# Two memory value chunks computed in three split terms, with the memory rows split too and the cached memory loads moved behind them

## What was changed

The chunks 1 and 2 of the memory values are split as the attention's chunks are: each takes two slots of the ring, ScalarE copies the high half, VectorE subtracts for the low half. The memory rows MR (128 x 2048) are split as well, into MH (by ScalarE) and ML (by VectorE); these two tiles lie where CMK and CMV lie, so both loads now wait until chunk 2 has been used. The plain matmuls of the two chunks become three float32r terms. The load of H is issued before the value pages in place of after them.

```diff
--- before.py
+++ after.py
@@ -54,7 +54,7 @@
 AT = {c: i for i, c in enumerate(STREAM)}
 NCHUNK = len(STREAM)
 SLOTS = 8
-SPLIT = ("k", "v")
+SPLIT = [("k", 0), ("k", 1), ("v", 0), ("v", 1), ("xv", 1), ("xv", 2)]
 
 
 LOADS = []
@@ -75,7 +75,7 @@
         units[at] += c[0] not in ("kp", "vp")
         raw[c], lands[c] = at, 16 * units[at]
         at = (at + 1) % SLOTS
-        if c[0] in SPLIT:
+        if c in SPLIT:
             before[c, "hi"] = held[at]
             held[at] = c
             hi[c] = at
@@ -84,7 +84,7 @@
 
 
 RAW_SLOT, HI_SLOT, HELD_BY, LANDED = ring()
-NSPLIT = {c: n for n, c in enumerate(c for c in STREAM if c[0] in SPLIT)}
+NSPLIT = {("k", 0): 0, ("k", 1): 1, ("v", 0): 2, ("v", 1): 3, "mem": 4, ("xv", 1): 5, ("xv", 2): 6}
 
 
 VCOL, _n = {}, 0
@@ -170,6 +170,8 @@
         H = at("H", [P, KT, TOK], F32, RX + 8448)
         CMK = at("CMK", [P, KT, NMEM], F32, RX + 16384)
         CMV = at("CMV", [P, 2, D], F32, RX + 24576)
+        MH = at("MH", [P, KT, NMEM], F32R, RX + 16384)
+        ML = at("ML", [P, KT, NMEM], F32R, RX + 24576)
         PB = [at(f"PB{i}", [P, 2, WIN], F32, RX + 32768 + 8192 * i) for i in range(2)]
         WT = at("WT", [P, 8, P], F32, RX + 49152)
         VM = at("VM", [P, 2, D], F32, RX + 53248)
@@ -443,6 +445,8 @@
             pool.wait_ge(v_ok, 10)
             store(io["v"][P:TOK], VDL[:, :])
 
+            pool.wait_ge(chunk_done, AT["v", 1] + 1)
+            pool.dma_start(H[:, :, :], io["own"]).then_inc(h_in, 16)
             for n in range(4):
                 slot = RAW_SLOT["vp", n]
                 if n == 3:
@@ -451,8 +455,7 @@
                 pool.indirect_dma_start(RAW[slot][:, :], None, io["cache_v"],
                                         bass.IndirectOffsetOnAxis(ap=IDX[:, PAGES + n:PAGES + n + 1], axis=0)).then_inc(vp_in[n], 16)
 
-            pool.wait_ge(chunk_done, AT["v", 1] + 1)
-            pool.dma_start(H[:, :, :], io["own"]).then_inc(h_in, 16)
+            pool.wait_ge(chunk_done, AT["xv", 2] + 1)
             pool.dma_start(CMK[:, :, :].rearrange("p k n -> p (k n)"), io["cache_mem_k"]).then_inc(cm_in, 16)
             pool.dma_start(CMV[:, :, :], io["cache_mem_v"]).then_inc(cv_in, 16)
             pool.wait_ge(dpv_done, 1)
@@ -584,10 +587,12 @@
                     act.wait_ge(c_scaled, 2)
                     for c in range(CT):
                         act.activation(CC[:, c, :], CC[:, c, :], ACT.Silu, scale=vec("ln_g", c), bias=vec("ln_b", c)).then_inc(c_silu, 1)
+            copy(MH[:, :, :], MR[:, :, :]).then_inc(w_hi, 1)
             weights_taken(0, 0)
             head_exp(1, 0)
             head_exp(1, 1)
             weights_taken(1, 1)
+            split("xv", 1)
 
             act.wait_ge(d_step, 6)
             act.wait_ge(w_turned, 1)
@@ -598,6 +603,7 @@
             act.wait_ge(d_exp, 2)
             copy(SDN[:, DS:2 * DS], SDN[:, 0:DS]).then_inc(d_exp, 1)
             values_taken(0)
+            split("xv", 2)
             head_exp(2, 0)
             head_exp(2, 1)
             values_taken(1)
@@ -919,6 +925,8 @@
             head_max(1, 0)
             head_max(1, 1)
             head_weights(1)
+            dve.wait_ge(w_hi, NSPLIT["mem"] + 1)
+            dve.tensor_tensor(ML[:, :, :], MR[:, :, :], MH[:, :, :].bitcast(F32), ALU.subtract).then_inc(w_lo, 1)
 
             dve.wait_ge(kp_used, 4)
             dve.tensor_tensor(PS[:, 3, 512 - P:512], PS[:, 3, 512 - P:512], SDB[:, 0:P], ALU.add).then_inc(d_step, 1)
@@ -1310,6 +1320,18 @@
                 if n < 8:
                     x.then_inc(v_done, 1)
 
+            def memory_values_split(c, blocks=(0, 1)):
+
+                hi, lo = halves_of("xv", c)
+                for a in blocks:
+                    toks = slice(P * a, P * a + P)
+                    for k in range(KT):
+                        cols = slice(256 * k, 256 * k + 256)
+                        x = three(PS[:, 7, 256 * a:256 * a + 256], MH[:, k, toks], ML[:, k, toks], hi[:, cols], lo[:, cols],
+                                  k == 0, k == KT - 1)
+                    if a == 1:
+                        x.then_inc(chunk_done, 1)
+
             def memory_values(c, blocks=(0, 1)):
                 w = chunk_of("xv", c)
                 for a in blocks:
@@ -1381,14 +1403,14 @@
             memory_values(0, (1,))
             scores(2)
             pe.wait_ge(vm_ok, 1)
-            memory_values(1)
+            memory_values_split(1)
             scores(3)
             pe.wait_ge(d_step, 3)
             turn_weights(2)
             pe.wait_ge(vm_ok, 2)
-            memory_values(2, (0,))
+            memory_values_split(2, (0,))
             values(2)
-            memory_values(2, (1,))
+            memory_values_split(2, (1,))
 
             pe.wait_ge(p_done, 2 * NH)
             pe.wait_ge(d_exp, 3)
```

## The computation

```python
def mem_kv(mem, w_xk, w_xv):              # mem (1, 256, 1024), w_xk and w_xv (1024, 1024)
    B, M, _ = mem.shape
    return ((mem @ w_xk).reshape(B, M, N_X_HEADS, X_HEAD_DIM),
            (mem @ w_xv).reshape(B, M, N_X_HEADS, X_HEAD_DIM))

def trunk_layer(h, attn_fn, conv_prev, mem_k, mem_v, lam_init, lw):
    xn = rms_norm(h, n_mix_pre)
    u = xn @ w_in                         # q, k, v, and the two halves of the gated convolution
    ...
    att = rms_norm(attn_fn(q, k, v), subln_g) * (1.0 - lam_init)
    conv, conv_state = conv_branch(glu, conv_prev, dw_w, dw_b, ln_g, ln_b)
    merged = jnp.concatenate([att.reshape(B, T, ATT_WIDTH) * beta_att, conv * beta_conv], axis=-1)
    h = h + rms_norm(merged @ w_out, n_mix_post)
    h = h + rms_norm(cross_attention(rms_norm(h, n_x_pre), mem_k, mem_v, w_xq, w_xo), n_x_post)
    xf = rms_norm(h, n_ffn_pre)
    f = (jax.nn.silu(xf @ w_gate) * (xf @ w_up)) @ w_down
    return h + rms_norm(f, n_ffn_post), k, v, conv_state
# prompt: mem_k, mem_v = mem_kv(mem_prompt, ...); decoded sequences: cache_mem_k, cache_mem_v
```

## The kernel as it stood

| | |
|---|---|
| time, median of 3 runs | 426.45 us (426.38 to 427.7) |
| time of the profiled execution | 426.08 us |
| span of its cores, first to last instruction | 412.9 to 423.8 us |
| granted TensorE clock, mean of a core | 0.989 to 0.998 |
| TensorE matmuls busy (the page's core) | 396.0 us, 94% |
| VectorE, ScalarE, GpSimd busy | 42%, 24%, 12% |
| chain of waits, by engine | PE 87%, DMA 5%, DVE 4%, ACT 3% |
| bytes moved by DMA | 85.74 MB, mean 202 GB/s |
| memory values, plain float32 (L1319) | 29.1 us busy, 128 records |
| cached memory keys and values | 1024.0 KB each, landing 25.7 and 28.8 us after issue |

### One profiled run, no edit

How to read it: one execution, slowest core, us unless ns; L and a number is a source line. 1 busy time by engine, 2 the same in 40 slices (tenths; PEclk the granted TensorE clock), 3 DMA queues, 4 the chain that set the end, 5 groups by cost and what they waited for, 6 DMA issues and landing times.

```text
span 423.5 us, 6621 instructions; the slowest of 8 cores (412.9 to 423.8 us)
## 1 busy us (share of the span) xinstructions
PE 396.0 (94%) x2873; PEld 359.8 (85%) x2873; DVE 176.5 (42%) x404; ACT 100.5 (24%) x179; POOL 50.8 (12%) x57
## 2 busy tenths in 40 slices
PE   2499999999999999999999989898999999999993
PEld 2388999999978887767799979687999999999993
DVE  0008979398489313645502381505631211111104
ACT  0125771010200115715354030431130000020000
POOL 1000000100279830160001000000000000000001
PEclk9979999999999999999999999999999999999999
DMA  7999950800350440749999956328589988998001
GB/s 156 253 312 336 344 205 1 299 0 2 101 190 22 126 123 2 260 170 321 330 355 341 368 176 252 116 93 303 180 265 292 292 293 289 296 298 287 2 0 51
DMA packets 15145, 85.74 MB, mean 202 GB/s; under 512 B 2111, under 2 KB 2771, under 8 KB 6412
## 3 DMA queue, kind: packets, MB, share of 16 engines
q1 hardware_dynamic: 11088, 70.94, 49.5%
q0 software_dynamic: 2928, 12.84, 9.3%
q10 hardware_dynamic: 1100, 1.55, 1.7%
HBM read 83.56 MB, written 1.74 MB: 201 GB/s over the span
## 4 chain that ended last, share of the span: by engine, by line
PE 87%; DMA 5%; DVE 4%; ACT 3%; issue 1%; ACTq 0%; DVEq 0%
PE PS L1549 18%; PE PS L1563 9%; PE PS L1420 9%; PE PS L1179 5%; PE PS L1319 5%; DMA RAW<-in_weights 5%; PE PS L1202 4%; PE PS L1147 4%; PE PS L1149 4%; PE PS L1148 4%; PE PS L1302 4%; PE PS L1304 4%; PE PS L1303 3%; PE PS L1262 2%; PE PS L1211 2%; PE PS L1334 1%
## 5 line engine op out<-in xcount | busy, mean ns | idle before, releaser
L1549 PE MATMUL PS<-HX,RAW 128*128 128x132 f32 x704 | 80.4, 277 | 1.8 <-DVE HX L1024 1.6
L1549 PEld LDWEIGHTS PS<-HX,RAW 128*128 128x128 f32 x704 | 79.6, 190 | 2.5 <-issue 1.7
L1420 PE MATMUL PS<-HX,RAW 128*128 128x132 f32 x384 | 44.5, 277 | 1.2 <-DVE HX L1008 0.8
L1420 PEld LDWEIGHTS PS<-HX,RAW 128*128 128x128 f32 x384 | 43.7, 190 | 2.1 <-issue 2.0
L1563 PE MATMUL PS<-HID,RAW 128*128 128x132 f32 x352 | 39.8, 276 | 0.0
L1563 PEld LDWEIGHTS PS<-HID,RAW 128*128 128x128 f32 x352 | 39.7, 190 | 0.0
L831 DVE SCALAR_TENSOR_TENSOR CY<-GLU,VECS,CY 128x162 f32<-128x162 f32 x120 | 36.1, 378 | 0.0
L1147 PE MATMUL PS<-XLH,WH 128*128 128x344 f32 x96 | 31.6, 329 | 0.0
L435 POOL DMA_INDIRECT RAW<-in_cache_k,IDX x16 | 30.3, 1894 | 4.9 <-issue 4.9
L1149 PE MATMUL PS<-XLH,WL 128*128 128x344 f32 x96 | 30.8, 321 | 0.0
L1148 PE MATMUL PS<-XLH,WH 128*128 128x344 f32 x96 | 30.8, 321 | 0.0
(11 more groups left out here) (261 smaller groups left out, 524.6 us busy)
## 6 DMA issues: line engine op xcount, KB each, us to landing
RAW<-in_weights SPq DMA_DIRECT2D x62, 1024.0 KB, 5.6
X<-in_x SPq DMA_DIRECT2D x8, 529.0 KB, 25.9
RAW<-in_weights ACTq DMA_DIRECT2D x4, 256.0 KB, 10.5
MR<-in_mem SPq DMA_DIRECT2D x4, 256.0 KB, 9.3
CMK<-in_cache_mem_k POOLq DMA_DIRECT2D x1, 1024.0 KB, 25.7
CMV<-in_cache_mem_v POOLq DMA_DIRECT2D x1, 1024.0 KB, 28.8
H<-in_own POOLq DMA_DIRECT2D x1, 528.0 KB, 23.8
BIAST<-bias_rows POOLq DMA_DIRECT2D x1, 512.0 KB, 9.7
```

Source lines behind the costliest of these rows:

```text
L1420: x = pe.matmul(PS[:, (0 if a else 4) + n, 0:TOK], w[:, cols], HX[:, k, :], start=(i % 2 == 0 and j == 0), stop=(i % 2 == 1 and j == 3))
L1549: x = pe.matmul(PS[:, GU_BANK[f % 4] + n, 0:TOK], w[:, cols], HX[:, k, :], start=(k == 0), stop=(k == KT - 1))
```

## A guess before measuring

The prediction took TensorE to bound the stretch where the change acts. Its terms, 2.6 us less for the matmuls and 0.3 us of waiting, summed to 2.3 us less: 424.2 us, between 422.9 and 426.3, with a 0.68 chance of faster.

## On the chip

Run time went down by 0.77%.

The kernel after takes 425.23 us (median of 14 runs) and the kernel before, run beside it, 428.1 us. These medians hold some executions of a slower state with a lower granted clock on one die, which the ratio leaves out: it is 0.9923, with a 95% interval of 0.9904 to 0.9943, so it is faster by 0.57 to 0.96%, or 2.4 to 4.1 us. The kernel before was at 426.45 us in the three runs that the prediction started from, so the ratio, not the difference from 426.45 us, is the result. The profiled execution took 424.77 us, with spans of 412.1 to 422.9 us.

What follows compares the result with a forecast made beforehand.

Steps and rivals of the forecast that it cites:

- The pace at 256 columns: TensorE, memory value chunks 1 and 2: a float32r matmul over 256 columns takes 0.119 us, from a line through two wider ones.
- The rival: Chunks 1 and 2: pace stays at 0.157 us, the chunks take 15.1 us, time 427.8 us; chance of slower 0.09.
- the matmul term: TensorE, memory value chunks 1 and 2: from 14.1 us to 11.5 us, 2.6 us less.
- The new side: The two chunks after the change: 48 float32r matmuls each, 5.7 us a chunk, 11.5 us for both.
- The old side: The two chunks before the change: 7.17 us a chunk, 3.62 us half a chunk, taken as 14.1 us for both.
- VectorE's third subtraction: Chunk 2's, 2.28 us, between head 2's weights and head 3's maximum: may end just after TensorE is ready; 0.3 us allowed.
- Loads and ring: Ring loses two slots, first output chunks load later, 2 MB cached memory starts behind chunk 2: needed late enough, nothing counted.
- the sum: Whole kernel: 2.6 us less from the matmuls, 0.3 us of waiting against it, so 2.3 us less.

## Looking back

### Why the prediction was right in its direction and its main term, and what it missed

The main cause of the measured gain is the pace of the two memory value chunks on TensorE. Before, they took 7.11 + 3.46 + 3.46 = 14.03 us of plain float32; after, 5.94 + 2.95 + 2.95 = 11.84 us of float32r, in blocks that TensorE runs without gaps. With the plain matmuls put back and everything else of the change kept, the blocks were 7.17 and 3.62 us long again (with the ends of their last matmuls), as before the change, and the stretch from head 0's scores to the first output matmul went from 54.2 to 54.3 us back to 56.3 to 56.4 us on cores without waits. This shows 2.07 us of the gain; the ratio stands for 2.4 to 4.1 us, and where the rest comes from is open.

- **The pace at 256 columns.** The forecast drew a line through the paces of two other float32r matmuls, 0.157 us at 344 columns and 0.231 us at 512, and took 0.119 us from it (the line itself gives 0.118 us); measured 0.120 us. The rival, that the pace stays at 0.157 us, would have made the two chunks 15.1 us; it did not happen. A weight load's record is 0.19 us long in these chunks, and a matmul still starts every 0.120 us, so the loads overlap the matmuls at 256 columns too.
- **The size of the matmul term.** 2.6 us were forecast, and the pace gave 2.30 us. The new side was right: 11.5 us forecast, 96 x 0.120 = 11.52 us measured. The old side was too long. The forecast put it at 14.1 us, somewhat under the 14.41 us of the blocks' durations, but the 64 plain steps of 0.216 us make 13.82 us. Most of the difference is the 0.2 us by which the first and last steps of chunk 1 beside the scores are longer; the split chunk has them too, so they were not there to save.
- **VectorE's third subtraction.** The forecast allowed 0.3 us of waiting for the low half of chunk 2, and some 0.25 us was measured: on all eight cores TensorE starts the chunk 0.14 to 0.15 us behind the end of the subtraction, 0.14 to 0.18 us later behind the turn of the weights than before, and its first step is 0.07 us longer. With the plain matmuls put back the subtraction ended before TensorE came to the chunk, and this wait was gone. The low half of chunk 1 did fall into idle time, as forecast: it is ready 2.0 to 2.1 us ahead. Together the stretch shrinks by 2.07 us against the forecast 2.3 us.
- **Loads and ring.** That the later output chunks and the 2 MB of cached memory cost nothing held: no wait for an output chunk, the cached memory landed within 18.7 us, and the loads moved alone gave a ratio of 1.0025 (0.9991 to 1.0058).
- **What the sum lacked.** 2.07 us are 0.48% of 428.1 us, and the measured gain is 0.57 to 0.96%. The forecast read one core's trace. On four other cores of that same execution a small VectorE addition for the decoded tokens started 0.9 to 1.8 us later behind the instruction ahead of it than on the other cores, which held TensorE for 0.67 to 1.6 us ahead of head 2's scores; after the change no core shows more than 0.3 us of it. This can fill the difference where such a core is the slowest, but it was not shown to do so in the timed runs. Its cause stays open: the moved loads alone left it (1.3 to 1.5 us on the other die's cores), and two small VectorE instructions put ahead of it in the kernel before left 0.5 to 0.9 us. With the plain matmuls back but the splits and loads kept, it was gone but for 0.2 us on one core, so the shorter matmuls are not what removes it. The three traced kernels with the splits (the kernel after, with the plain matmuls back, and with one subtraction later) show little of it, at most 0.5 us, and the three without them show 0.5 to 1.8 us on one die each; the splits without the moved loads were not run. The ratio with the plain matmuls back, 0.9980 (0.9943 to 1.0016), leaves room for a gain of this kind and for none.

That the predicted time of 424.2 us lies only 1.0 us under the measured median is in part luck: the kernel before took 428.1 us beside it in place of 426.45 us, the gain was larger than the forecast 2.3 us, and the two misses pull opposite ways.

### What to carry to other kernels

Price a split matmul by the distance of starts at two widths the kernel already runs, and read the line at the new width. Price the matmuls that it replaces in the same way, by their steps and not by the length of a merged block: here 0.2 us of longer steps beside the scores stood in both kernels and were counted as a saving. Put the split's copies and subtractions where the trace shows their engine waiting, and compare each one's end with the start of the matmul that needs it: here one subtraction of 2.3 us placed later cost some 0.7 us. Read a stretch on all cores before summing, since a wait can stand on one die only.

### What the runs showed of the hardware that was not expected

The subtraction of the memory rows sometimes takes 3.36 us in place of 2.28 us. It does so where GpSimd's small addition of the decoded values starts just before it; where the subtraction starts first, the GpSimd addition (1.26 to 1.35 us in the kernel before) is the longer one (kernel after, timelines of core 1, then of core 6; lengths in the second column):

```profile
172.76 1.31 POOL L444 TENSOR_TENSOR VDL<-VDL,V 4x512 f32<-4x512 f32 x1 [6.12 <-DMA VDL<-V]
172.85 3.36 DVE L929 TENSOR_TENSOR ML<-MR,MH 128x2048 fp32r<-128x2048 f32 x1
```

```profile
172.26 2.29 DVE L929 TENSOR_TENSOR ML<-MR,MH 128x2048 fp32r<-128x2048 f32 x1
172.33 3.36 POOL L444 TENSOR_TENSOR VDL<-VDL,V 4x512 f32<-4x512 f32 x1 [6.28 <-DMA VDL<-V]
```

Whichever starts second ends about when the two lengths have passed one after the other (1.31 + 2.28 = 3.59 us from 172.76 us on core 1, where the end is at 176.21 us). The Trainium skill, "SBUF — State Buffer", section "SBUF: two separate sides", says that VectorE and GpSimd share a port pair as an exclusive lock, which a VectorE instruction with two SBUF inputs takes against a GpSimd instruction that reads SBUF, the later one being blocked; the trace agrees. It cost nothing here, since VectorE waits for the key pages next (1.51 us left on core 1).

The spread between cores, 412 to 424 us, is made before the change's stretch: head 0's scores start between 156 and 168 us in both kernels. The gate and up projections take 80.7 to 80.8 us on some cores and 81.7 to 82.3 us on others in every kernel traced but the one before, those with all memory chunks plain included, so this is not the change's.
